# Gated delta rule beside a projection: gate rows by DMA, block transposes on VectorE, two-pass norm sums, and an inverse applied to values less kept state

## The chip, the cores and the metric

The kernel runs on one NeuronCore of a Trainium2 chip. The number that counts is the device time of one execution in microseconds (us), from launch to the last result. The engines of the core work side by side, each through its own list of instructions in order: TensorE (PE in the profile) multiplies matrices into PSUM, VectorE (DVE) and ScalarE (ACT) compute element by element, GpSimd (POOL) computes masks here and issues some transfers, SyncE (SP) issues the loads of weights. They wait for each other on semaphores.

## The reference, cut to what matters

The whole is two transformer-like blocks over 512 positions of width 2048. The first block projects the normed input and feeds a spatial gate, an attention over a memory and a *gated delta rule* with eight heads; the second block holds two more attentions. The change lies in the delta rule, the rest stays as it is. Per head, in chunks (the reference's are 64 positions long, the kernel's 128, which gives the same outputs):

```
q = l2norm(q) * 128 ** -0.5;  k = l2norm(k);  beta = sigmoid(b)
gc = cumsum(g) within the chunk;  decay[i, j] = exp(gc_i - gc_j), j <= i
a = strict_lower((k * beta) k^T * decay)
T = (I + a)^-1
value = T (v * beta);   k_cumdecay = T (k * beta * exp(gc))
attn = lower(q k^T * decay)
per chunk:  v_new = value - k_cumdecay @ state
            o     = (q * exp(gc)) @ state + attn @ v_new
            state = state * exp(gc_last) + (k * exp(gc_last - gc))^T @ v_new
out = rmsnorm(o) * silu(z)
```

## The kernel before

All weights stream through in units of 128 output columns. A unit is a gemm of 16 k tiles, and each k tile is three matmuls over 512 positions (high and low parts of weights and activations in fp32r: `mm` in `gemm`, L1161). Weights come in by SP; ACT rounds each unit to its high part (`hi`, L286, four instructions), DVE subtracts to get the low part (`lo`, L644, four instructions).

A head of the delta rule has four units: q, k, v and z, here units 0 to 3. PE's order is written out by hand in `beside` (L1380): the delta rule of head p is cut into pieces and laid between the k tiles of the four units of head h = p + 1, in a loop that runs seven times (h = 1 to 7). Head 7's delta rule lies beside the next four units (the spatial gate's). Nothing plans this at run time: each engine takes its list in order, so what stands behind a waiting instruction waits too.

In unit 0 PE makes the two 128x128 products per chunk and transposes k and v. The inverse T is then built by doubling: level k joins blocks of 2^k to blocks of 2^(k+1). XI holds the inverse, YI its transpose, ML the level's part of the matrix (masked by POOL). One level is: PE transposes XI (`level_u`, L1316; ACT copies it to YI), PE multiplies (UI, copied by ACT), PE multiplies again (`level_w`, L1333), DVE subtracts from XI (`level`, L931). Level 1 lies in unit 0, 2 and 3 in unit 1, 4 and 5 in unit 2, level 6 across into unit 3. In unit 3 the four chunks follow: `new_values`, `chunk_out`, and DVE's state update between two chunks (`states`, L947).

The norms of q and k and of the output are sums over 128 partitions: a matmul of fp32 ones with the squares (`norm_sum`, `out_sum`). The gate's cumulative sums and beta are needed along the free dimension for every head; PE makes those rows by eight instructions from columns that POOL copied (`gate_rows`).

On DVE a unit's list is: `lo` of the next weights, a level, four instructions of the convolution, one clamp, then a second level or, behind unit 2, `states`; on ACT: copies of a level, `hi`, copies, then the three instructions of a sigmoid.

Of the kernel before, what the change touches and what calls it, by code (L numbers as in the profile page):

```python
# [12 lines left out]
P = 128  # L13
S = 512
# [68 lines left out]
def build(nc, w, xT, memT, consts, negatives, params, ws_t, bs_b, rel, x1_dram, outT):  # L83
    with ExitStack() as ctx:
# [18 lines left out]
        gate = {n: sb("gate_" + n, [P, NB * DN]) for n in ("a", "t", "g", "gc", "beta", "ekd", "ebg", "egl")}  # L103
# [17 lines left out]
        GSEL, BSEL, EG, DEC, KB, AT, AI, KBG = (tl(i) for i in range(20, 28))  # L121

        NK, KDEC = DEC, tl(11)
        VB, QG, XI, YI, UI = (tl(i) for i in range(4, 9))
        ML, VN, ST, OSQ, OR = tl(9, 2), tl(12)[:, 0:P], tl(15)[:, 0:P], tl(13), tl(14)
        QA, KA, VA, VATOK, SGA = (tl(i) for i in range(4, 9))
# [26 lines left out]
        def v3(a):  # L153
# [12 lines left out]
            ab_ps ab_exp ab_ln ab_alog ab_g ab_cum ab_beta ab_e ab_fin ab_gc  # L166
# [3 lines left out]
            dn_y dn_sig dn_s dn_sq dn_ss dn_r dn_n  # L170
            sel gb eg bb kb dec_in dec_e kk at ai tp kbg m_lvl y_ps u_ps u_sb w_ps xy nk_ps nk
            vn_ps vn o_ps s_ps st o_sq o_ss o_r qg 
# [30 lines left out]
        def _(pool):  # L203
            def sel(h):

                nc.gpsimd.tensor_copy(v3(GSEL), gate_v["g"][:, :, bass.ds(h, 1)].broadcast_to([P, NB, P]))
                nc.gpsimd.tensor_copy(v3(BSEL), gate_v["beta"][:, :, bass.ds(h, 1)].broadcast_to([P, NB, P])).then_inc(sem["sel"], 1)
# [11 lines left out]
            pool.wait_ge(sem["ab_fin"], 1)  # L219

            pool.wait_ge(sem["sp_done"], GM)
            sel(0)
# [59 lines left out]
        def _(act):  # L282
# [105 lines left out]
            A(gate["ebg"][:, :], gate["gc"][:, :], ACT.Exp)  # L388
# [42 lines left out]
            def tables(h):  # L431
                act.wait_ge(sem["gb"], h + 1)
                A(EG, pb[4][:, :], ACT.Exp).then_inc(sem["eg"], 1)
                act.wait_ge(sem["dec_in"], h + 1)
                A(DEC, DEC, ACT.Exp).then_inc(sem["dec_e"], 1)

            def level(h, k):
                if k >= 2:
                    act.wait_ge(sem["y_ps"], (LEVELS - 2) * h + (k - 1))
                    A(YI, pb[4][:, :], ACT.Copy)  # L440
                act.wait_ge(sem["u_ps"], LEVELS * h + k + 1)
                n = S if k == 0 else S // 2
# [19 lines left out]
            def dn_unit(h, j, pre=none, mid1=none, mid2=none):  # L462
# [33 lines left out]
            def states(h):  # L496
                def copies():
                    negated_keys(h)
                    new_values(h)
                return copies  # L500
# [13 lines left out]
            dn_unit(0, 2, mid2=lambda: tables(0))  # L514
            dn_unit(0, 3, mid2=levels(0, 0, 1))
            with act.Fori(1, DN) as h:
# [10 lines left out]
                dn_unit(h, 3, mid2=levels(h, 0, 1))  # L527
# [113 lines left out]
        def _(dve):  # L641
# [105 lines left out]
            V.tensor_tensor(gate["ebg"][:, :], gate["ebg"][:, :], gate["beta"][:, :], ALU.mult).then_inc(sem["ab_fin"], 1)  # L747
# [77 lines left out]
            def dn_unit(h, j, pre=none, mid1=none, mid2=none):  # L825
# [25 lines left out]
                mid2()  # L851
                dve.wait_ge(sem["dn_r"], 2 * h + j + 1)
# [47 lines left out]
            def tables(h):  # L900

                dve.wait_ge(sem["bb"], h + 1)
                V.tensor_tensor(KB, KTT, pb[2][:, :], ALU.mult).then_inc(sem["kb"], 1)
                dve.wait_ge(sem["eg"], h + 1)
                for c in range(NB):
                    ins = V.tensor_scalar(blk(DEC, c), pb[4][:, c * P:(c + 1) * P],  # L906
# [13 lines left out]
            def scaled(h):  # L920
# [5 lines left out]
                V.tensor_tensor(v3(KBG), v3(pb[5][:, :]), col("ebg"), ALU.mult)  # L926
# [4 lines left out]
            def level(h, k):  # L931

                n = LEVELS * h + (k + 1)
                if k == 0:
                    dve.wait_ge(sem["m_lvl"], n)
                    V.tensor_tensor(v3(YI), chunks(C["ident"]), v3(blk(ML, 0, NB)), ALU.subtract)  # L936
                    dve.wait_ge(sem["u_sb"], n)
                    V.tensor_tensor(v3(XI), chunks(C["ident"]), v3(UI), ALU.subtract).then_inc(sem["xy"], 1)
# [8 lines left out]
            def states(h):  # L947
                for c in range(NB - 1):
# [646 lines left out]
```

## Time and profile before

| | us |
|---|---|
| median of three timed runs | 2097.53 (2096.72 to 2099.75) |
| span of the profiled execution, first to last instruction | 2095.1 |
| PE busy | 2040.7 (97%) |
| VectorE busy | 1046.9 (50%) |
| ScalarE busy | 839.5 (40%) |
| GpSimd busy | 148.7 (7%) |

The profiled execution is known by its span; the median of the timed runs lies 2.4 us above that span, which is what goes on around the first and the last instruction. The delta rule's stage takes from about 275 us to 870 us. "Busy" of PE counts pipelined matmuls whose rows overlap, so the price of a PE instruction is read from start to start, not from the length of its row. The start of a unit is the start of its first k tile's first matmul.

### The profile page before, as it was taken

To read this page: it belongs to the slowest core of one execution; us is meant where nothing else is said; L and a number is where in the kernel's file an instruction comes from. 1 tells how busy PE (TensorE), PEld (TensorE's weight loads), DVE (VectorE), ACT (ScalarE), POOL (GpSimd) and SP (SyncE) were. 2 spreads that over 40 slices of the span, in tenths; PEclk is the share of its full clock that TensorE was granted. 3 is DMA by queue.
4 is the path that set the end of the run, shared out by engine and by line. 5 is a ranking of instruction groups with operands and counts; after the bars stand their busy time and mean duration, and the time that the engine had idled before them with its cause. 6 is when DMAs were issued, how large, how long until landed. Compare 5 with 4: busy or idle time off the path is not lost.

```text
span 2095.1 us, 29149 instructions
## 1 busy us (share of the span) xinstructions
PE 2040.7 (97%) x9994; PEld 1691.0 (81%) x9994; DVE 1046.9 (50%) x1763; ACT 839.5 (40%) x1619; POOL 148.7 (7%) x163
## 2 busy tenths in 40 slices
PE   6899999999999999999999999999999999998999
PEld 5788778888888888878878888888888888887887
DVE  7754465554655465464445544444544444445332
ACT  6443343444444443452334434343433434344221
POOL 2200001210211021000100000000000000000110
PEclk9999999999999999999999999999999999999999
DMA  7222212111211111224432122222222222222432
GB/s 291 101 102 80 79 61 81 46 55 60 73 48 60 60 62 59 91 95 146 148 125 99 71 100 72 93 85 80 85 80 105 80 86 80 86 79 100 147 135 78
DMA packets 31523, 191.82 MB, mean 92 GB/s; under 512 B 3840, under 2 KB 4096, under 8 KB 11136
## 3 DMA queue, kind: packets, MB, share of 16 engines
q1 hardware_dynamic: 22608, 164.64, 21.9%
q0 software_dynamic: 5760, 18.88, 2.6%
q10 hardware_dynamic: 3120, 7.83, 1.0%
q8 instruction: 23, 0.38, 0.1%
q14 instruction: 12, 0.10, 0.0%
HBM read 182.94 MB, written 8.39 MB: 91 GB/s over the span
## 4 chain that ended last, share of the span: by engine, by line
PE 88%; DVE 7%; ACT 2%; issue 2%; DMA 1%; DVEq 0%; POOL 0%; ACTq 0%
PE gemm L1144 74%; PE pb L1144 12%; PE pb L1147 2%; DVE w_lo L650 2%; DVE scratch L936 0%; DVE scratch L918 0%; ACT w_hi L294 0%; DVE big L711 0%; DMA raw<-in_w 0%; DMA scratch<-in_memT 0%; ACT scratch L306 0%; DVE scratch L677 0%; DVE scratch L906 0%; DVE scratch L929 0%; DVE scratch L959 0%
## 5 line engine op out<-in xcount | busy, mean ns | idle before, releaser
L1144 PE MATMUL gemm<-act_lo,w_hi 128*128 128x512 f32 (+1 forms) x2640 | 984.6, 383 | 10.9 <-DVE act_lo L672 10.8
L1144 PE MATMUL gemm<-act_hi,w_hi 128*128 128x512 f32 x2384 | 963.9, 404 | 12.7 <-DVE act_lo L659 11.3
L1144 PE MATMUL gemm<-act_hi,w_lo 128*128 128x512 f32 x2384 | 932.7, 391 | 0.0
L1144 PEld LDWEIGHTS gemm<-act_lo,w_hi 128*128 128x128 f32 x2640 | 495.4, 192 | 101.7 <-issue 16.8
L1144 PEld LDWEIGHTS gemm<-act_hi,w_hi 128*128 128x128 f32 x2384 | 449.7, 189 | 105.7 <-issue 20.6
L1144 PEld LDWEIGHTS gemm<-act_hi,w_lo 128*128 128x128 f32 x2384 | 448.7, 188 | 96.0
L650 DVE TENSOR_TENSOR w_lo<-raw,w_hi 128x512 fp32r<-128x512 f32 x628 | 403.4, 705 | 238.9 <-ACT w_hi L294 237.1
L294 ACT ACTIVATE w_hi<-raw 128x512 fp32r<-128x512 f32 x628 | 343.1, 618 | 399.2 <-PE gemm L1144 394.4
L1144 PEld LDWEIGHTS pb<-scratch 128*128 128x128 f32 (+1 forms) x1440 | 191.2, 188 | 38.9 <-issue 14.2
L1144 PE MATMUL pb<-scratch 128*128 128x64 f32 (+6 forms) x1440 | 217.2, 291 | 0.0
L231 POOL TENSOR_TENSOR scratch<-scratch,cst 128x512 f32<-128x512 f32 x56 | 78.3, 1404 | 481.0 <-DVE scratch L915 288.4
L1046 DVE SCALAR_TENSOR_TENSOR scratch<-gemm,scratch 128x512 f32<-128x512 f32 x24 | 16.6, 692 | 151.9 <-PE gemm L1144 151.7
L1147 PE MATMUL pb<-cst,scratch 128*128 128x128 f32 x492 | 71.0, 275 | 19.5 <-DVE scratch L687 12.5
L1147 PEld LDWEIGHTS pb<-cst,scratch 128*128 128x128 f32 x492 | 58.7, 141 | 36.8 <-DVE scratch L687 13.5
L440 ACT ACTIVATE scratch<-pb 128x512 f32<-128x512 f32 x40 | 23.8, 594 | 124.1 <-PE pb L1147 124.1
L306 ACT ACTIVATE scratch<-pb,eps 128x512 f32<-128x512 f32 (+1 forms) x44 | 30.0, 683 | 84.0 <-PE pb L1144 84.0
L299 ACT ACTIVATE scratch<-scratch 128x512 f32<-128x512 f32 x56 | 35.1, 626 | 56.5 <-DVE scratch L1040 28.3
L564 ACT ACTIVATE scratch<-big 128x512 f32 x16 | 10.1, 632 | 117.5 <-DVE big L1002 117.5
L264 POOL DMA_DIRECT2D scratch<-in_rel x7 | 3.8, 537 | 677.0 <-DVE scratch L1093 677.0
L1002 DVE TENSOR_TENSOR big<-gemm,scratch 128x512 f32 x16 | 11.0, 689 | 73.9 <-PE gemm L1144 73.9
L1144 PE MATMUL pb<-scratch,cst 128*128 128x512 f32 (+1 forms) x74 | 37.4, 606 | 7.0 <-DVE scratch L1007 3.7
L443 ACT ACTIVATE scratch<-pb 128x256 f32<-128x256 f32 (+1 forms) x56 | 23.2, 414 | 48.2 <-PE pb L1144 26.6
(193 smaller groups left out, 1340.3 us busy)
## 6 DMA issues: line engine op xcount, KB each, us to landing
raw<-in_w SPq DMA_DIRECT2D x157, 1024.0 KB, 4.8
big<-in_xT ACTq DMA_DIRECT2D x4, 1024.0 KB, 8.5
scratch<-in_xT POOLq DMA_DIRECT2D x16, 256.0 KB, 3.1
x<-big POOLq DMA_DIRECT2D x16, 256.0 KB, 2.3
scratch<-x POOLq DMA_DIRECT2D x16, 256.0 KB, 3.9
outT<-scratch POOLq DMA_DIRECT2D x16, 256.0 KB, 3.7
scratch<-in_memT ACTq DMA_DIRECT2D x2, 1024.0 KB, 8.2
scratch<-in_rel POOLq DMA_DIRECT2D x8, 256.0 KB, 2.9
```

The lines of the kernel that those rows point to most:

```text
L231: nc.gpsimd.tensor_tensor(v3(blk(ML, NB * (k % 2), NB)), v3(AT), C[f"level{k}"].rearrange("p (c t) -> p c t", c=1).broadcast_to([P, NB, P] ...
L294: A(w_hi[slot][:, c], raw[slot][:, c], ACT.Copy).then_inc(sem["hi"], 1)
L299: st.then(A(E, SS, ACT.Exp, scale=-1.0))
L306: st.then(A(dst, src, ACT.Ln, bias=eps[:, 0:1], scale=scale))
L440: A(YI, pb[4][:, :], ACT.Copy)
L443: A(UI[:, 0:n], pb[2][:, 0:n], ACT.Copy).then_inc(sem["u_sb"], 1)
L564: A(SQ, x1, ACT.Square)
L650: V.tensor_tensor(w_lo[slot][:, c], raw[slot][:, c], w_hi[slot][:, c].bitcast(F32), ALU.subtract)\
L1002: V.tensor_tensor(big[:, bass.ds((2 * i + j) * S, S)], bank[u0 % 2][:, :], blk(XIN, NB * j, NB), ALU.add)\
L1046: V.scalar_tensor_tensor(dst, bank[slot(j)][:, :], SCALE if j == 0 else 1.0, R12, ALU.mult, ALU.mult)\
L1144: return nc.tensor.matmul(out, a, b, start=start, stop=stop, skip_group_check=skip)
L1147: return nc.tensor.transpose(out, a, C["ident"])
```

## The change

Four things change in the delta rule.

1. *Gate rows.* `gate_rows` on PE and the copies on POOL go. DVE transposes the cumulative sums and beta once (32 x 32 blocks), POOL writes them to DRAM, and per head POOL reads two rows back, each broadcast over all partitions (`rows`). The tables (KB, EG, DEC) are then built from SBUF.
2. *Inverse.* At level 0 and levels 1 to 4, where blocks are at most 32 wide, DVE's block transpose makes the other orientation; PE's transposes and ACT's copies of them stay at level 6 only.
3. *Norm sums.* The squares are written twice by ACT, once rounded to fp32r; DVE subtracts to get the low part; PE sums high and low in two fp32r passes.
4. *Values.* `negated_keys` (four products, one copy) goes. For chunks 1 to 3 PE multiplies keys by the state (`kept_keys`), DVE subtracts that from the values (VD), and one product with the inverse gives the new values.

The core of the diff:

```diff
         @block.gpsimd
+            def rows(h):
+                for j, row in enumerate((GROW, BROW)):
+                    pool.dma_start(row.rearrange("p (c t) -> p c t", t=P), rows_dram[j].rearrange("(c h) t -> h c t", h=DN)[h].partition_broadcast(P))\
+                        .then_inc(sem["rows_in"], 16)
...
             def head(h, last=False):
                 levels(h)
                 if not last:
-                    pool.wait_ge(sem["bb"], h + 1)
-                    sel(h + 1)
+                    pool.wait_ge(sem["kb"], h + 1)
+                    pool.wait_ge(sem["eg"], h + 1)
+                    pool.wait_ge(sem["dec_in"], h + 1)
+                    rows(h + 1)
...
         @block.scalar
+            def squares(hi_part, whole, src, done):
+                A(hi_part, src, ACT.Square)
+                A(whole, src, ACT.Square).then_inc(sem[done], 1)
...
             def out_norm(h):
                 act.wait_ge(sem["o_ps"], h + 1)
-                A(OSQ, pb[5][:, :], ACT.Square).then_inc(sem["o_sq"], 1)
-                rsqrt(OR, pb[0][:, :], 1.0 / P, "o_ss", h + 1, "o_r")
+                squares(OSH, OSQ, pb[5][:, :], "o_sq")
+                rsqrt(OR, pb[0][:, :], -1.0 / P, "o_ss", h + 1, "o_r")
...
                 def after_v():
+                    tables(h)
                     out_norm(p)
-                    tables(h)
...
         @block.vector
                 V.tensor_tensor(SS, Y, E, ALU.mult).then_inc(sem["dn_s"], 1)
                 mid2()
+                dve.wait_ge(sem["dn_sq"], 2 * h + j + 1)
+                V.tensor_tensor(NSL, SQ, NSH.bitcast(F32), ALU.subtract).then_inc(sem["dn_sl"], 1)
                 dve.wait_ge(sem["dn_r"], 2 * h + j + 1)
...
                 if k < LEVELS - 1:
                     V.tensor_tensor(even(XI, k), even(XI, k), packed(pb[3][:, 0:S // 2], k), ALU.subtract).then_inc(sem["xy"], 1)
+                    if k < LEVELS - 2:
+                        dve.wait_ge(sem["xy"], n)
+                        V.transpose(YI, XI).then_inc(sem["yt"], 1)
...
             def states(h):
-                for c in range(NB - 1):
+                for c in range(NB):
+                    if c:
+                        dve.wait_ge(sem["ks_ps"], (NB - 1) * h + c)
+                        V.tensor_tensor(VD, blk(VB, c), pb[3][:, P:2 * P], ALU.subtract).then_inc(sem["vd"], 1)
+                    if c == NB - 1:
+                        break
                     dve.wait_ge(sem["s_ps"], (NB - 1) * h + c + 1)
...
+            def out_low(h):
+                dve.wait_ge(sem["o_sq"], h + 1)
+                V.tensor_tensor(OSL, OSQ, OSH.bitcast(F32), ALU.subtract).then_inc(sem["o_sl"], 1)
...
+                def after_v():
+                    tables(h)
+                    out_low(p)
+                dn_unit(h, 2, lambda: level(p, 6), lambda: states(p), after_v)
...
         @block.tensor
+            def kept_keys(h, c):
+                pe.wait_ge(sem["st"], (NB - 1) * h + c)
+                mm(pb[3][:, P:2 * P], blk(KGT, c), ST).then_inc(sem["ks_ps"], 1)
...
             def out_sum(h):
-                pe.wait_ge(sem["o_sq"], h + 1)
-                mm(pb[0][:, :], C["ones"], OSQ).then_inc(sem["o_ss"], 1)
+                pe.wait_ge(sem["o_sl"], h + 1)
+                mm(pb[0][:, :], sums[:, P:2 * P], OSH, True, False)
+                mm(pb[0][:, :], sums[:, P:2 * P], OSL, False, True).then_inc(sem["o_ss"], 1)
...
-                part(3, 1, 5)
-                negated_keys(p)
-                part(3, 5, 6)
+                part(3, 1, 4)
                 for c in range(NB):
+                    if c:
+                        part(3, 2 + 3 * c, 3 + 3 * c)
+                        kept_keys(p, c)
+                        part(3, 3 + 3 * c, 4 + 3 * c)
                     new_values(p, c)
-                    part(3, 6 + 2 * c, 7 + 2 * c)
+                    part(3, 4 + 3 * c, 5 + 3 * c)
                     chunk_out(p, c)
-                    part(3, 7 + 2 * c, 8 + 2 * c)
-                if h is not None:
-                    gate_rows(h)
                 part(3, 14, 15)
                 out_sum(p)
```

On ACT, behind the copies of the new values in unit 3 (`vn_ps`), the list of a loop turn was, from the sigmoid's last instruction to the exponential of the decay table:

```order
L301 ACTIVATE scratch<-scratch 128x512 [waits act_steps]
L456 ACTIVATE scratch<-pb 128x512 [waits o_ps]
L306 ACTIVATE scratch<-pb,eps 128x512 [waits o_ss]
L307 ACTIVATE scratch<-scratch 128x512 [waits act_steps]
L433 ACTIVATE scratch<-pb 128x512 [waits gb]
L435 ACTIVATE scratch<-scratch 128x512 [waits dec_in]
```

and is in the changed kernel:

```order
L309 ACTIVATE scratch<-scratch 128x512 [waits act_steps]
L447 ACTIVATE scratch<-scratch 128x512 [waits kbg,rows_in]
L449 ACTIVATE scratch<-scratch 128x512 [waits dec_in]
L313 ACTIVATE parts<-pb 128x512 [waits o_ps]
L314 ACTIVATE scratch<-pb 128x512
L319 ACTIVATE scratch<-pb,eps 128x512 [waits o_ss]
```

The output's square stood ahead of the tables; now both squares stand behind the table's exponential, which waits for DVE (`dec_in`).

On DVE, from the sigmoid's product of unit 2 (VT) to unit 3's clamp, the changed list is this; the last row but one is new, `out_low`, and stands behind the tables:

```order
L854 TENSOR_TENSOR scratch<-scratch 128x512 [waits dn_sig]
L913 TENSOR_TENSOR scratch<-scratch 128x512 [waits dn_n]
L915 TENSOR_SCALAR scratch<-scratch,gate_gc 128x128
L919 TENSOR_TENSOR scratch<-scratch,cst 128x512 [waits dec_e]
L977 TENSOR_TENSOR parts<-scratch,parts 128x512 [waits o_sq,dve_steps]
L871 TENSOR_SCALAR scratch<-gemm 128x512 [waits unit]
```

On PE the end of unit 3 was, from the last chunk's output to the norm sum of the output, eight instructions of `gate_rows`, a k tile and the sum:

```order
L1144 MATMUL pb<-cst,scratch 128x128 [waits sel]
L1144 MATMUL pb<-cst,scratch 128x128 x3
L1147 MATMUL pb<-cst,scratch 128x128 x4
L1144 MATMUL gemm<-act_hi,w_hi 128x512
L1144 MATMUL gemm<-act_lo,w_hi 128x512
L1144 MATMUL gemm<-act_hi,w_lo 128x512
L1144 MATMUL pb<-scratch,cst 128x512 [waits o_sq]
```

and is now, from the last chunk's first product on:

```order
L1176 MATMUL pb<-scratch 128x128 [waits vd]
L1176 MATMUL gemm<-act_hi,w_hi 128x512
L1176 MATMUL gemm<-act_lo,w_hi 128x512
L1176 MATMUL gemm<-act_hi,w_lo 128x512
L1176 MATMUL pb<-scratch 128x128 [waits vn]
L1176 MATMUL pb<-scratch 128x128
L1176 MATMUL pb<-parts,sums 128x512 [waits o_sl]
L1176 MATMUL pb<-parts,sums 128x512
```

One k tile of three gemm matmuls stands between the last chunk's output and the sum as well (the rows that would repeat are left out). What `gate_rows` filled there is gone, and the sum waits for `out_low` (`o_sl`) in place of ACT's square (`o_sq`).

## Rows read from the trace of the kernel before

**Rows 1.** The page, busy us of each engine (share of the span) and instructions.

```profile
PE 2040.7 (97%) x9994; PEld 1691.0 (81%) x9994; DVE 1046.9 (50%) x1763; ACT 839.5 (40%) x1619; POOL 148.7 (7%) x163
```

**Rows 2.** Windows, units 3, 0, 1, 2: length, PE PEld DVE ACT POOL busy, PEclk, DMA.

```profile
499.04:518.28 19.24, 19.24 (x113) 15.52 (x112) 8.74 (x16) 6.88 (x15) 0.00 (x0) 1.00 0.15 55
518.28:534.28 16.00, 16.00 (x93) 13.73 (x92) 13.50 (x20) 6.80 (x13) 4.64 (x3) 1.00 0.03 4
534.28:551.70 17.42, 16.54 (x91) 13.68 (x90) 8.84 (x16) 6.95 (x13) 3.86 (x3) 1.00 0.31 117
551.70:569.43 17.73, 17.73 (x103) 15.04 (x102) 8.41 (x14) 9.07 (x18) 2.40 (x3) 1.00 0.17 59
```

**Rows 3.** PE's timeline, end of unit 3: start, length, instructions (start to start prices).

```profile
514.70 1.05 PE L1144 MATMUL pb<-cst,scratch 128*128 128x128 f32 x8
515.59 0.60 PE L1147 MATMUL pb<-cst,scratch 128*128 128x128 f32 x4
...
516.49 0.40 PE L1144 MATMUL gemm<-act_hi,w_lo 128*128 128x512 f32 x1
516.73 1.02 PE L1144 MATMUL pb<-scratch,cst 128*128 128x512 f32 x2
...
517.82 0.40 PE L1144 MATMUL gemm<-act_lo,w_hi 128*128 128x512 f32 x1
```

**Rows 4.** PE's timeline, chunks of unit 3 (an fp32 product is two records).

```profile
505.00 0.49 PE L1144 MATMUL pb<-scratch 128*128 128x128 f32 x2
...
506.03 0.60 PE L1144 MATMUL pb<-scratch 128*128 128x128 f32 x4
...
508.31 0.83 PE L1144 MATMUL pb<-scratch 128*128 128x128 f32 x6
...
509.69 0.71 PE L1144 MATMUL pb<-scratch 128*128 128x128 f32 x4
```

**Rows 5.** DVE's timeline in unit 3; in brackets the idle time before.

```profile
506.12 0.43 DVE L843 TENSOR_SCALAR scratch<-scratch 128x512 f32<-128x512 f32 x1
506.67 0.29 DVE L951 COPY scratch<-pb 128x128 f32<-128x128 f32 x1
...
515.22 0.69 DVE L847 TENSOR_TENSOR scratch<-scratch 128x512 f32<-128x512 f32 x1 [2.96 <-ACT scratch L301]
```

**Rows 6.** ACT's timeline in unit 3: the last new values, the output's square.

```profile
513.07 0.28 ACT L452 ACTIVATE scratch<-pb 128x128 f32<-128x128 f32 x1 [2.35 <-PE pb L1144]
...
515.10 0.58 ACT L456 ACTIVATE scratch<-pb 128x512 f32<-128x512 f32 x1
```

**Rows 7.** DVE's timeline, head 0: the four decay table instructions.

```profile
306.12 1.12 DVE L906 TENSOR_SCALAR scratch<-pb,gate_gc 128x128 f32<-128x128 f32 x4
```

**Rows 8.** Timelines in unit 1: PE's level 2, DVE's low parts, DVE's clamp.

```profile
536.47 1.00 PE L1144 MATMUL pb<-scratch 128*128 128x64 f32 x8
...
538.45 2.50 DVE L650 TENSOR_TENSOR w_lo<-raw,w_hi 128x512 fp32r<-128x512 f32 x4 [2.59 <-ACT w_hi L294]
...
544.66 0.43 DVE L843 TENSOR_SCALAR scratch<-scratch 128x512 f32<-128x512 f32 x1
```

**Rows 9.** DVE by line: an instruction with two SBUF inputs beside POOL's multiply.

```profile
L936 DVE TENSOR_TENSOR scratch<-cst,scratch 128x512 f32<-128x512 f32 x8 | 14.1, 1768 | 0.0
```

**Rows 10.** PE's timeline at the start of the kernel: two waits.

```profile
48.70 0.69 PE L1147 MATMUL pb<-cst,scratch 128*128 128x128 f32 x2 [5.10 <-DVE scratch L687]
68.88 0.62 PE L1147 MATMUL pb<-cst,scratch 128*128 128x128 f32 x2 [5.10 <-DVE scratch L687]
```

**Rows 11.** Windows of 0.5 us behind those waits, columns as in rows 2.

```profile
49.00:49.50 0.50, 0.50 (x4) 0.50 (x3) 0.50 (x2) 0.50 (x2) 0.00 (x0) 0.50 1.00 426
...
52.00:52.50 0.50, 0.50 (x6) 0.50 (x6) 0.50 (x3) 0.25 (x1) 0.17 (x1) 1.00 0.00 0
...
69.00:69.50 0.50, 0.50 (x3) 0.50 (x4) 0.00 (x0) 0.50 (x2) 0.50 (x1) 0.50 0.00 0
```

**Rows 12.** The page, DMA issues: KB each, median us from issue to landing.

```profile
scratch<-in_xT POOLq DMA_DIRECT2D x16, 256.0 KB, 3.1
```

More of the change, by code:

```diff
@@ L101, in build @@
         g2 = sb("g2", [P, KT])
-        gate = {n: sb("gate_" + n, [P, NB * DN]) for n in ("a", "t", "g", "gc", "beta", "ekd", "ebg", "egl")}
+        gate = {n: sb("gate_" + n, [P, NB * DN]) for n in ("a", "t", "g", "gc", "beta", "ekd", "egl")}
+        gate_rows = sb("gate_rows", [P, 2 * NB * DN])
         small = sb("small", [P, 16])
@@ L120, in build @@
         QT, KTT, VT, SZ = tl(16), tl(17), tl(18), tl(19)
-        GSEL, BSEL, EG, DEC, KB, AT, AI, KBG = (tl(i) for i in range(20, 28))
-        NK, KDEC = DEC, tl(11)
+        GROW, BROW, EG, DEC, KB, AT, AI, KGT = (tl(i) for i in range(20, 28))
+        KDEC = tl(11)
         VB, QG, XI, YI, UI = (tl(i) for i in range(4, 9))
         ML, VN, ST, OSQ, OR = tl(9, 2), tl(12)[:, 0:P], tl(15)[:, 0:P], tl(13), tl(14)
+        VD = tl(12)[:, P:2 * P]
+        NSH, NSL, OSH, OSL = (parts[:, i * S:(i + 1) * S] for i in range(4))
         QA, KA, VA, VATOK, SGA = (tl(i) for i in range(4, 9))
@@ L218, in _ @@
                 nc.gpsimd.tensor_tensor(x, x, XR, ALU.mult).then_inc(sem["x_np"], 1)
-            pool.wait_ge(sem["ab_fin"], 1)
-            pool.wait_ge(sem["sp_done"], GM)
-            sel(0)
+            pool.wait_ge(sem["rows_t"], 2)
+            for j in range(2):
+                for q in range(NB):
+                    t = slice(q * 32, (q + 1) * 32)
+                    pool.dma_start(rows_dram[j][:, t], gate_rows[t, j * 32:(j + 1) * 32]).then_inc(sem["rows_out"], 16)
+            pool.wait_ge(sem["rows_out"], 16 * 2 * NB)
+            pool.wait_ge(sem["mixed"], XA)
+            rows(0)
             def levels(h):
@@ L428, in _, with tables @@
                 st.leave(XA)
-            def tables(h):
-                act.wait_ge(sem["gb"], h + 1)
-                A(EG, pb[4][:, :], ACT.Exp).then_inc(sem["eg"], 1)
+            def tables(h, first=False):
+                act.wait_ge(sem["rows_in"], 32 * h + 32)
+                if not first:
+                    act.wait_ge(sem["kbg"], h)
+                A(EG, GROW, ACT.Exp).then_inc(sem["eg"], 1)
                 act.wait_ge(sem["dec_in"], h + 1)
@@ L513, in _ @@
                 dn_unit(0, j)
-            dn_unit(0, 2, mid2=lambda: tables(0))
-            dn_unit(0, 3, mid2=levels(0, 0, 1))
+            dn_unit(0, 2, mid2=lambda: tables(0, True))
+            dn_unit(0, 3, mid2=levels(0, 1))
             with act.Fori(1, DN) as h:
@@ L746, in _ @@
             dve.wait_ge(sem["ab_e"], 1)
-            V.tensor_tensor(gate["ebg"][:, :], gate["ebg"][:, :], gate["beta"][:, :], ALU.mult).then_inc(sem["ab_fin"], 1)
+            for j, name in enumerate(("gc", "beta")):
+                V.transpose(gate_rows[:, j * 32:(j + 1) * 32], gate[name][:, :]).then_inc(sem["rows_t"], 1)
             lo(U_V + 1, (U_V + 1) % 2)
@@ L971, in _ @@
                 dn_unit(h, 1, lambda: level(p, 4), mid2=lambda: level(p, 5))
-                dn_unit(h, 2, lambda: level(p, 6), lambda: states(p), lambda: tables(h))
+                def after_v():
+                    tables(h)
+                    out_low(p)
+                dn_unit(h, 2, lambda: level(p, 6), lambda: states(p), after_v)
                 z_of_head(h, lambda: head_out(p))
@@ L978, in _, with last_states @@
             u_unit(0, lambda: level(last, 4), lambda: level(last, 5))
-            z_unit(1, lambda: level(last, 6), lambda: states(last))
+            def last_states():
+                states(last)
+                out_low(last)
+            z_unit(1, lambda: level(last, 6), last_states)
             u_unit(1, lambda: head_out(last))
@@ L1590 @@
     x1 = nc.dram_tensor("x1", (KT, P, S), F32, kind="Internal").ap()
+    rows = nc.dram_tensor("rows", (2, NB * DN, P), F32, kind="Internal").ap()
     out = nc.dram_tensor("outT", (KT, P, S), F32, kind="ExternalOutput").ap()
-    build(nc, *args, x1, out)
+    build(nc, *args, x1, rows, out)
     r = run_bass_kernel_spmd(nc, [{f"in_{n}": a for n, a in arrays.items()}], core_ids=[0])
```

106 lines of the change are left out of this document (37 added, 69 removed).

## Prediction, written before the changed kernel ran

> **What bounds the kernel now.** I read the page's busy line first [rows 1]: PE is busy for 97% of the span, so PE's list sets the time, and an edit pays by what it takes out of that list and costs by what it makes PE wait for. Then the windows of one loop turn [rows 2]: units 3, 0, 1 and 2 take 19.24 + 16.00 + 17.42 + 17.73 = 70.39 us, at full clock, with PE idle only in unit 1 (17.42 - 16.54 = 0.88). There are seven such turns. DVE and ACT are half idle in them, but they work in chains, and a chain that PE waits for is on the path however idle its engine is. So I then read PE, DVE and ACT in order of time in unit 3, where the chunks pass the state on [rows 3 to 6], and the norm's chain in unit 1 [rows 8]. The profiled span is 2095.1; the median of the timed runs, 2097.53, is 2.4 above it. The terms below are differences within the trace, and I add them to the median.
>
> **PE work removed.** From start to start [rows 3]: four fp32 products 515.59 - 514.70 = 0.89; four transposes and two gemm steps 516.49 - 515.59 = 0.90, at 0.23 a step (516.49 to 516.73) 0.44 for the transposes; the fp32 sum with two steps 517.82 - 516.49 = 1.33, so 0.87. Two fp32r passes are two steps, 0.46, so each sum saves 0.41. Per turn: gate rows 0.89 + 0.44 = 1.33; transposes of levels 0 and 2 to 5, 5 x 0.44 = 2.20; negated keys 0.89; three sums 1.23. That is 5.65, of which 2.63 in unit 3, 0.44 in unit 0 and 1.29 in each of units 1 and 2. `kept_keys` is the old second product of `new_values`, so it adds no PE work. If nothing new were waited for, this would be a gain of some 45 us.
>
> **Unit 3: two new waits.** Times are counted from its start T (499.04).
> - The first is the start of the states. DVE's clamp ends at 506.12 + 0.43 and its first state copy runs from T+7.63 to 7.92 [rows 5]. DVE's list up to there is unchanged. PE comes earlier, since the negated keys and a k tile are gone, and its first `kept_keys` must wait for that copy, to T+8.0. The saved 0.89 and more is waited away there.
> - From there the chain per chunk is longer. Before, product pair and k tile took 1.14 ((508.31 - 506.03) / 2) and three products with a k tile 1.38 (509.69 - 508.31); one product with a k tile takes 1.03 (506.03 - 505.00) [rows 4]. Now a chunk is `kept_keys`, `new_values` and `chunk_out`, each with a k tile: 1.03 + 1.03 + 1.38 = 3.44. The subtraction on DVE in between costs at least the 0.29 of the copy [rows 5] and at most 0.69 for a whole row of it; at 0.3 it ends 0.5 + 0.3 after `kept_keys` starts, inside the 1.03. Third `kept_keys` at 8.0 + 2 x 3.44 = 14.9, last `new_values` 15.9, its copy on ACT 0.5 later (the 0.49 of that product) at T+16.4. It stood at 513.07 - 499.04 = 14.0 [rows 6].
> - The sum of the output is the second wait, and the large one. Before, ACT squared the output at once behind the sigmoid (515.10) [rows 6] while PE did the gate rows. Now sigmoid, tables and square are one chain through two engines. From the last copy: sigmoid and VT start 515.22 - 513.07 = 2.15 later [rows 5, 6]; VT and KB 0.65 each, about the 0.69 of their kind with a little overlap; four table instructions 1.12 from PSUM [rows 7], at least the 0.43 of one such row from SBUF [rows 5], I take 0.9, as the nearest row is the same instruction; the exponential 0.55 until ACT starts the next; two squares 2 x 0.58 [rows 6]; the low part 0.69. Sum 2.15 + 1.30 + 0.9 + 0.55 + 1.16 + 0.69 = 6.75, with hand-overs 6.85, so the sum can start at T+23.25. PE has only `chunk_out` and one k tile left: 15.9 + 1.03 + 1.14 = 18.1. It waits 5.15.
> - Then 0.46, a k tile and 0.1: the unit ends at T+24.5, against 19.24: **+5.25**.
>
> **Units 0 to 2.** Unit 0 loses the level 0 transposes: -0.44. By then KB, DEC and the tables are done (they were done in unit 0 before), so DVE starts it with less in front of it and the 0.88 at the second level goes; late next is nothing: I place that update about 0.7 ahead of PE. In units 1 and 2 the norm's chain becomes late. DVE's low parts start 538.45 - 536.47 = 1.98 behind PE's first level, the clamp ends 545.09 - 538.45 = 6.64 later [rows 8]; between them now stands a transpose. No row shows one: at least 0.43 (one SBUF input, 128 x 512), at most 1.77 (two SBUF inputs beside POOL [rows 9]); I take 0.69, the usual length of a 128 x 512 instruction [rows 5], since it reads one input. Behind the clamp: sigmoid 1.98, product 0.69, two squares 0.63 + 0.55, low part 0.69, hand-overs 0.1. From the unit's start: 0.69 + 1.98 + 6.64 + 0.69 + 1.98 + 0.69 + 1.18 + 0.69 + 0.1 = 14.65. PE arrives after 15 k tiles (10.3) and four level groups of 0.9 at 13.9. It waits 0.8; in unit 1 some 1.15, because the subtraction reads two SBUF inputs while POOL masks level 5 (bounds 0.69 to 1.77 [rows 9]). Unit 1: -0.88 - 1.29 + 1.15 = -1.02. Unit 2: -1.29 + 0.85 = -0.44.
>
> POOL may start its multiply at the same update as the transpose. The Trainium skill, "SBUF — State Buffer" (SBUF: two separate sides), says that GpSimd and a VectorE instruction with two SBUF inputs hold a port pair exclusively, so that the later one stands still; the 1.77 [rows 9] agrees, and by that rule unit 1's wait would be 1.35 in place of 1.15.
>
> **The clock.** PE idled twice for 5.10 us at the start of the kernel [rows 10]; behind both the granted clock was 0.50, that is 1.2 GHz, and it was back at 2.4 GHz by 52.0 in the first [rows 11]. My wait of 5.15 is of that length. About 3.2 us at half clock cost between a third (4 matmuls to 6 per half us [rows 11]) and a half, 1.05 to 1.6; gemm steps over 512 columns are near the half, so 1.5 per turn. The Trainium skill, "TensorE: Matmul & The Clock Gate" (HAM oscillation), warns that idle gaps repeated in a loop make the clock drop in every turn; these rows agree, and by it all seven turns pay.
>
> **The rest.** Head 0: two sums with a square and a subtraction more in their chains, 2 x 0.8, less its gate rows 1.33: +0.3 (bounds -2.1 to +0.8). Head 7, beside units without convolution and tables: -0.44 - 0.88 - 4 x 0.44 = -3.1, unit 3 an estimated +1.4 by the same steps without them: -1.7. The row loads hide: POOL issues them behind level 6's mask, some 7 us into unit 2, and KB runs 19 us into unit 3, 30 us later by the lengths of [rows 2]; 256 KB land in 3.1 [rows 12]. Past that cover of 27, each us would cost 7.
>
> **Sum.** Per turn 5.25 - 0.44 - 1.02 - 0.44 = +3.35, x 7 = 23.5; clock 7 x 1.5 = 10.5; rest -1.4. Together +32.6: **2130 us**. Own range 2110 to 2137: at the cheap ends (table 0.43, transpose 0.43, a product and k tile 0.83, no clock) a turn costs 2.0; at the dear ones (table 1.12, subtraction 1.77, clock 1.6) 5.8.
>
> **Rivals.**
> - *The clock stays up* (20 in 100). For it: the falls in rows 10 and 11 are but two. Then -10.5: 2120.
> - *Port contention stretches the transposes and low parts to 1.77* (12 in 100). For it: rows 9; against it: that row reads two SBUF inputs, the transpose one. Two transposes and a subtraction more lie in unit 1's chain (+1.7), one and a subtraction in unit 2's (+1.1): 7 x 2.8 = 20, so 2150.
> - *The output sum finds its operand in time* (9 in 100): faster. It needs ACT and DVE to run the tables while the chunks pass, so that the 5.15 goes and with it the clock: 2130 - 36 - 10.5 = 2083. It decides from a wait under 2 us per turn. Against it: both engines take their lists in order, and the sigmoid stands behind the last copy.
> - *Removed PE work is all there is* (3 in 100): 2097.5 - 45 - 7 x 0.88 - 1 = 2045.
> - *The rows come late*, so that the change doesn't relieve the tables (3 in 100): they move in pieces of 512 B in place of 2 KB. Against it: they would have to take 30 us, ten times the 3.1 [rows 12], before they cost 7 x 3 = 21: 2151.
>
> The forecast has 53 in 100. This kernel can be told from no change beyond 0.2% (4 us). Slower takes the forecast, the clock's, the ports' and the late rows' cases, less a little where small errors add up: 0.86; same 0.03; faster 0.11. The range 2104 to 2148 leaves out the two fast cases and part of the dear ones.
>
> **What would show it.** PE idle about 5 us before the output's sum on `o_sl`, released by DVE, seven times, and a PEclk near 0.50 behind it; unit 3 of 24 us or more; PE waiting near 2 us on the first state copy; waits near 1 us before each norm sum; no wait at level 2; DVE transposes of 0.69; row loads landing well before KB. I am wrong if the output sum's wait is under 2 us or if the inverse's levels become late.

## The result, and the profile after

The changed kernel takes 2127.79 us (median of 4 runs, 2127.03 to 2128.62), the kernel before beside it 2097.12: a ratio of 1.0144, 95% interval 1.0132 to 1.0156. It is slower, by 30.7 us; predicted were 2130 and a range of 2104 to 2148. A run's time lies 1.5 to 1.9 above its own span (2127.56 and 2126.0 here), not the 2.4 given for the kernel before, which set the span of one execution against the median of others.

The page's busy line, to be held against [rows 1]: PE has 320 instructions less and still a longer span (2126.0 against 2095.1), so its busy share falls from 97% to 95%.

```profile
PE 2016.2 (95%) x9674; PEld 1665.3 (78%) x9674; DVE 1088.8 (51%) x1844; ACT 826.6 (39%) x1594; POOL 155.1 (7%) x171
```

One loop turn in windows, units 3, 0, 1, 2 from first to last gemm step, as in [rows 2]:

```profile
430.56:455.55 24.99, 18.32 (x94) 13.74 (x92) 11.64 (x25) 8.50 (x19) 0.00 (x0) 0.91 0.12 42
455.55:471.99 16.44, 16.44 (x89) 14.12 (x88) 13.35 (x18) 4.60 (x9) 4.71 (x4) 0.94 0.10 32
471.99:488.31 16.32, 15.38 (x84) 12.88 (x82) 10.18 (x16) 6.40 (x12) 3.78 (x3) 1.00 0.26 96
488.31:505.62 17.31, 16.71 (x96) 14.16 (x94) 9.71 (x16) 8.54 (x17) 2.78 (x3) 1.00 0.36 91
```

A turn is 75.06 long against 70.39, that is 4.67 more, and seven of them are 32.7; what lies outside the seven turns, the first and the last head above all, gives back 2.0. The loss sits in unit 3 (+5.75), where PE idles for 6.67 of 24.99 us, and PEclk is below 1.00 there and in unit 0. Units 1 and 2 are shorter by 1.10 and 0.42.

PE's longest kinds of waits in the delta rule's stage (us in total, times, longest; waits of other stages stand between them): the output's low part (line 977), the norm sums' low parts (860), and the first state copy (969).

```profile
PE pb L1176 <- DVE parts L977: 36.7, 8, 5.1
PE pb L1176 <- DVE parts L860: 13.6, 16, 1.8
...
PE pb L1176 <- DVE scratch L969: 11.8, 7, 1.7
```

Unit 3 on PE, to be held against [rows 3, 4]: the first `kept_keys` behind its wait, the second, the last new values, the last chunk's output, the last gemm step before the output's sum, the sum, and gemm steps behind it.

```profile
438.37 0.49 PE L1176 MATMUL pb<-scratch 128*128 128x128 f32 x2 [1.68 <-DVE scratch L969]
...
441.71 0.49 PE L1176 MATMUL pb<-scratch 128*128 128x128 f32 x2
...
446.09 0.40 PE L1176 MATMUL pb<-scratch 128*128 128x128 f32 x2
...
447.02 0.60 PE L1176 MATMUL pb<-scratch 128*128 128x128 f32 x4
...
447.93 0.40 PE L1176 MATMUL gemm<-act_hi,w_lo 128*128 128x512 f32 x1
453.25 1.22 PE L1176 MATMUL pb<-parts,sums 128*128 128x512 f32 x2 [4.93 <-DVE parts L977]
454.27 0.63 PE L1176 MATMUL gemm<-act_hi,w_hi 128*128 128x512 f32 x1
454.69 0.63 PE L1176 MATMUL gemm<-act_lo,w_hi 128*128 128x512 f32 x1
...
457.67 0.39 PE L1176 MATMUL gemm<-act_hi,w_lo 128*128 128x512 f32 x1
457.90 0.40 PE L1176 MATMUL gemm<-act_hi,w_hi 128*128 128x512 f32 x1
```

What PE waits for from 448.32 to 453.25 is read on ACT and DVE, in order of time. ACT: the last new values' copy, the sigmoid's end, the two tables' exponentials (447, 449), and only then the output's squares (313, 314):

```profile
446.52 0.28 ACT L461 ACTIVATE scratch<-pb 128x128 f32<-128x128 f32 x1 [3.06 <-PE pb L1176]
...
448.02 0.63 ACT L309 ACTIVATE scratch<-scratch 128x512 f32<-128x512 f32 x1
448.56 0.61 ACT L447 ACTIVATE scratch<-scratch 128x512 f32<-128x512 f32 x1
450.80 0.63 ACT L449 ACTIVATE scratch<-scratch 128x512 f32<-128x512 f32 x1 [1.62 <-DVE scratch L915]
451.33 0.58 ACT L313 ACTIVATE parts<-pb 128x512 fp32r<-128x512 f32 x1
451.81 0.59 ACT L314 ACTIVATE scratch<-pb 128x512 f32<-128x512 f32 x1
```

DVE, between those: VT, KB, the decay table's four instructions, its mask, and the low part that releases PE:

```profile
448.68 0.69 DVE L854 TENSOR_TENSOR scratch<-scratch 128x512 f32<-128x512 f32 x1 [2.74 <-ACT scratch L309]
449.29 0.68 DVE L913 TENSOR_TENSOR scratch<-scratch 128x512 f32<-128x512 f32 x1
449.89 0.87 DVE L915 TENSOR_SCALAR scratch<-scratch,gate_gc 128x128 f32<-128x128 f32 x4
451.46 0.69 DVE L919 TENSOR_TENSOR scratch<-scratch,cst 128x512 f32<-128x512 f32 x1 [0.70 <-ACT scratch L449]
452.50 0.69 DVE L977 TENSOR_TENSOR parts<-scratch,parts 128x512 fp32r<-128x512 f32 x1 [0.35 <-ACT scratch L314]
```

The output stands finished in PSUM near 447.6 (447.02 + 0.60). Its square starts at 451.33, since ACT holds the sigmoid and the tables' two exponentials ahead of it in its list, and the second exponential waits 1.62 for DVE.

The granted clock in windows of 0.5 us around that wait (columns as in [rows 2]) falls while PE still idles and stays at 1.2 GHz until past 457.5, as in [rows 11]:

```profile
450.00:450.50 0.50, 0.00 (x0) 0.00 (x0) 0.50 (x4) 0.00 (x0) 0.00 (x0) 1.00 0.00 0
...
451.00:451.50 0.50, 0.00 (x0) 0.00 (x0) 0.04 (x1) 0.50 (x2) 0.00 (x0) 0.50 0.00 0
...
457.00:457.50 0.50, 0.50 (x3) 0.40 (x2) 0.36 (x2) 0.50 (x2) 0.00 (x0) 0.50 0.00 0
...
458.00:458.50 0.50, 0.50 (x4) 0.41 (x3) 0.00 (x0) 0.50 (x1) 0.00 (x0) 1.00 0.00 0
```

The same fall, of the same length, stands behind the wait in each of the seven turns, 75 us apart; the kernel before has none in this stage.

DVE's transposes of levels 1 to 4 (times, busy us, mean ns), and the loads of the rows (issues, KB, median us to landing):

```profile
L955 DVE STREAM_TRANSPOSE scratch<-scratch 128x512 f32<-128x512 f32 x32 | 22.8, 712 | 1.1
```

```profile
scratch<-rows POOLq DMA_DIRECT2D x16, 256.0 KB, 7.0
```

### The profile page after: what moved, and what is told of

It reads as the page before. It is cut to its first block, busy times and chain, and to the rows that moved or that the text cites. A ratio compares the mean times of both kernels' runs of the same rounds, so it can differ in the third digit from the quotient of the medians.

```text
span 2126.0 us, 28698 instructions
## 1 busy us (share of the span) xinstructions
PE 2016.2 (95%) x9674; PEld 1665.3 (78%) x9674; DVE 1088.8 (51%) x1844; ACT 826.6 (39%) x1594; POOL 155.1 (7%) x171
## 4 chain that ended last, share of the span: by engine, by line
PE 80%; DVE 9%; ACT 6%; issue 3%; DMA 1%; DVEq 0%; POOL 0%; ACTq 0%
PE gemm L1176 69%; PE pb L1176 10%; DVE w_lo L656 2%; DVE scratch L847 2%; PE pb L1179 1%; ACT w_hi L302 1%; DVE scratch L848 1%; DVE scratch L845 1%; ACT scratch L308 1%; ACT scratch L307 1%; ACT scratch L309 1%; ACT parts L313 1%; DVE parts L860 1%; ACT scratch L314 1%; DVE scratch L857 1%
## 5 line engine op out<-in xcount | busy, mean ns | idle before, releaser
L1176 PE MATMUL pb<-scratch 128*128 128x64 f32 (+6 forms) x1376 | 213.0, 292 | 12.3 <-DVE scratch L969 11.8
L1176 PE MATMUL pb<-parts,sums 128*128 128x512 f32 (+2 forms) x240 | 53.9, 356 | 50.3 <-DVE parts L977 36.7
L456 ACT ACTIVATE scratch<-pb 128x256 f32<-128x256 f32 x48 | 18.5, 385 | 195.0 <-PE pb L1176 195.0
L1176 PEld LDWEIGHTS pb<-parts,sums 128*128 128x128 f32 x240 | 37.3, 196 | 63.3 <-DVE parts L977 40.2
L1179 PE MATMUL pb<-cst,scratch 128*128 128x128 f32 x300 | 42.0, 276 | 12.9 <-DVE scratch L693 12.6
L1179 PEld LDWEIGHTS pb<-cst,scratch 128*128 128x128 f32 x300 | 35.6, 141 | 20.2 <-DVE scratch L693 13.6
```

What stands on the lines that cost most here:

```text
L1176: return nc.tensor.matmul(out, a, b, start=start, stop=stop, skip_group_check=skip)
L1179: return nc.tensor.transpose(out, a, C["ident"])
```

## The experiments

Times are medians; every experiment has the kernel before beside it on the same chip (2096.4 to 2097.9). The changed kernel has not: a difference from it is one of two medians on two chips, on which the kernel before differs by up to 0.8.

**1. The queue order (e1).** Only the order of three blocks changes, on ScalarE and on VectorE:

```
 def after_v():              # ScalarE          # VectorE
+    out_squares(p)                             +    out_low(p)
     tables(h)                                       tables(h)
-    out_norm(p)   # squares and root           -    out_low(p)
+    out_rsqrt(p)
```

> The changed kernel, with the output's two squares on ScalarE and its low part on VectorE put ahead of the next head's tables; the same instructions otherwise. Theory: the wait of 4.93 us before the output's sum is the queue order. Behind the sigmoid (ends 448.56 in the trace of the changed kernel) the squares then end at 449.7, the low part at 450.4, and TensorE, free at 448.32, waits 2.1; the clock then stays at 2.4 GHz, which gives back another 2.1 per turn. 7 x (2.8 + 2.1) = 34: 2093 us. Rival 1: a wait of 2.1 still drops the clock, so only 7 x 2.8 = 20: 2108. Rival 2: the tables, now 1.9 later, become what TensorE waits for at the next products, and the wait only moves: about 2125.

Measured: 2104.99, ratio to the kernel before 1.0038 (1.0025 to 1.0052), 22.8 less than the changed kernel. The waits for the low part sum to 16.8 where they were 36.7, so 19.9 of the 22.8 are the wait itself. The wait, and the clock in three windows, at 1.2 GHz in the first two and back at 2.4 GHz in the last:

```profile
447.15 1.10 PE L1183 MATMUL pb<-parts,sums 128*128 128x512 f32 x2 [2.07 <-DVE parts L984]
```

```profile
447.50:448.00 0.50, 0.50 (x2) 0.36 (x2) 0.50 (x3) 0.00 (x0) 0.00 (x0) 0.50 0.00 0
...
450.00:450.50 0.50, 0.50 (x2) 0.40 (x2) 0.50 (x1) 0.50 (x2) 0.00 (x0) 0.50 0.00 0
...
451.00:451.50 0.50, 0.50 (x4) 0.41 (x3) 0.36 (x2) 0.50 (x2) 0.00 (x0) 1.00 0.00 0
```

The wait is the order: it went down to 2.07, as expected (2.1). My expectation of 2093 failed on the clock, which the first rival had right (2108): it fell in all seven turns also behind a wait of 2.07, for a shorter stretch. By PE's rows it costs 1.6 a turn there in place of 2.0, which makes the 2.9 by which e1 gains more than its wait. The tables were not late: no new wait stands in PE's list.

**2. The clock alone (e2).** The chain that ends the wait stays, and PE is kept busy during it, in the seven turns:

```
 def out_sum(h):
+    for _ in range(16):
+        mm(pb[2][:, :], sums[:, P:2 * P], act_hi[:, 0:S])
     pe.wait_ge(sem["o_sl"], h + 1)
```

> The changed kernel, with 16 one-pass matmuls over 512 columns (16 x 0.23 = 3.7 us) issued ahead of the wait for the output's sum in each loop turn; nothing reads their results. They fit into the wait of 4.93, so the chain that ends it isn't touched. Theory: the clock's fall behind the wait is a price of its own. In one turn of the changed kernel ten matmuls from 453.25 to 457.67 took 4.42 where ten at full clock take 2.3, so 2.1 a turn: 7 x 2.1 = 14.8, 2113 us, granted clock 1.00. By the 1.5 of the prediction 2117. Rival: the half clock costs nothing since other engines set the pace there: 2128.

Measured: 2113.58, 14.2 less than the changed kernel, 2.03 a turn. The filling matmuls, what is left of the wait, and two gemm steps behind it:

```profile
446.77 3.82 PE L1176 MATMUL pb<-act_hi,sums 128*128 128x512 f32 x16
451.86 0.74 PE L1176 MATMUL pb<-parts,sums 128*128 128x512 f32 x2 [1.27 <-DVE parts L977]
452.44 0.40 PE L1176 MATMUL gemm<-act_hi,w_hi 128*128 128x512 f32 x1
452.67 0.40 PE L1176 MATMUL gemm<-act_lo,w_hi 128*128 128x512 f32 x1
```

The gemm steps are 0.23 apart again instead of 0.42, and no window of the loop shows a clock under 1.00. PE does more work and the kernel is faster: the fall of the clock is a price of its own, 14.2 of the 30.7.

**3. The first state copy (e3).** VectorE's low parts of the next weights go from the head of the unit to behind the states:

```
-    lo(u + 2, u0 % 2)        # head of the unit, j == 2
     level(p, 6); taps; clamp
     states(p)
+    lo(4 * h + (U_DN + 4), U_DN % 2)
```

> The changed kernel, with VectorE's low parts of the next weights (2.5 us) moved from the head of the unit of the states to behind the states' copies. Theory: TensorE's wait of 1.68 for the first state copy is VectorE's list, and with 2.5 less in front of it the copy runs at about T+6 instead of T+7.5; TensorE arrives 6.1 into the unit, so some 0.2 is left: 7 x 1.45 = 10, 2118 us. The whole chain moves with it, so the wait before the output's sum stays near 4.9. Rival: the first copy waits for TensorE's own product, not for VectorE's list, or the saved time is waited away at the output's sum (the wait grows by 1.45): 2128.

Measured: 2117.74, 10.0 less. The waits for the copy fall from 11.8 to 1.2, those for the output's low part stay at 36.7. The second new wait is VectorE's list too. The trace shows one thing more: behind the same wait of 4.92 the clock stays low for about half as long in three of the seven turns as in the other four, and these three are 1.1 to 1.3 shorter (72.7 us against 73.8 to 74.0, from sum to sum). So the length of a wait alone does not set what the clock behind it costs.

**4. Squares ahead of the sigmoid, all three moves together (e4).** ScalarE does `out_squares(p)` right behind the last new values, VectorE `out_low(p)` behind the states and low parts, and PE has `part(3, 14, KT); out_sum(p)`.

> The changed kernel, with the low parts of the weights behind the states, the output's squares ahead even of the sigmoid, its low part right behind the states, and its sum one gemm tile later in TensorE's list. Theory: from the last product of the chunks to the sum there are then only the two squares (1.1) and the low part (0.7), and the tile covers 0.7 more: the wait falls from 4.93 to about 0.3 to 1, the clock stays up, the first state copy's wait goes. 7 x (4.3 + 2.1 + 1.45) = 55: 2073 us, range 2065 to 2085, which is faster than the kernel before. Rival: the sigmoid and the tables, 1.2 later, are then late for the next products, which wait for the decay table: up to 1.5 a turn, 2083. Rival: the removed work was never worth what it was counted at: no better than 2097.

Measured: 2084.59 (2079.68 to 2085.09), ratio 0.9937 (0.9923 to 0.9950): faster than the kernel before, at the slow end of what I expected. The wait for the sum is down to 0.52; a new one stands at level 2, 7 times, since the tables and what follows them on VectorE are later (the first rival's mechanism in another place; VectorE works through from the tables to the row waited for with 0.70 of idle time):

```profile
441.55 0.73 PE L1188 MATMUL pb<-parts,sums 128*128 128x512 f32 x2 [0.52 <-DVE parts L988]
...
459.89 1.08 PE L1188 MATMUL pb<-scratch 128*128 128x64 f32 x8 [0.91 <-DVE scratch L963]
```

The five runs lie at 2080 and 2085; what parts them stays open.

**5 to 8. Each part alone, on the kernel before.** In each, ScalarE keeps the old order, the output's square ahead of the tables.

Gate rows by DMA (p1):

> The kernel before, with one part of the change alone: the gate rows come by DMA, and TensorE's products and transposes for them go; the output's square stays ahead of the tables. Theory: 1.33 less of TensorE a turn, and the output's sum, which stood 1.05 behind its square, now comes 1.33 earlier and waits 0.3: 8 heads, 7 x 1.0 + 1.33 = 8.5, 2089 us. Rival (the row loads come late): slower, 2105 or more. Rival (removed work is all): 8 x 1.33 = 10.6, 2087.

Two-pass sums (p2):

> The kernel before, with one part of the change alone: the norm sums and the output's sum as two one-pass matmuls, with a second square and a low part before them. Theory: 0.41 less of TensorE three times a turn, and in unit 3 a wait of 0.3, since square and low part (0.58 + 0.69) end at 516.95 where TensorE arrives at 516.73; the norm sums find their operands in time, as TensorE still has its transposes in front of them: 7 x (1.23 - 0.3) = 6.5, 2091 us. Rival: the norm sums wait 0.7 each as in the changed kernel, and the part costs: 7 x (1.23 - 0.3 - 1.4) = -3.3, 2100.

Transposes on VectorE (p3):

> The kernel before, with one part of the change alone: the inverse's transposes of levels 0 and 2 to 5 by VectorE. Theory: 5 x 0.44 less of TensorE a turn, VectorE has the time, level 2's wait of 0.88 stays: 8 x 2.2 = 17.6, 2080 us, or 2085 where the norm sums begin to wait. Rival: VectorE's transposes stand in the chain of each level, and TensorE waits for them 0.7 each: 2097.

The inverse applied behind the kept state (p4):

> The kernel before, with one part of the change alone: the kept state's product is taken off the values before the inverse is applied, one product chain per chunk, no negated keys. Theory: 0.89 less of TensorE a turn, but 1.7 waited for the first state copy, as in the changed kernel; the chain's later end is covered by the gate rows that still stand before the output's sum: 7 x 0.8 = +5.7, 2103 us. Rival (removed work is all): 8 x 0.89 = 7, 2090. Rival (the longer chain shows at the output's sum as well): +2 a turn more, 2117.

| part alone | us | ratio to before (95%) | against before |
|---|---|---|---|
| rows (p1) | 2087.91 | 0.9951 (0.9937 to 0.9965) | -9.4 |
| sums (p2) | 2099.83 | 1.0013 (1.0004 to 1.0022) | +2.5 |
| transposes (p3) | 2084.76 | 0.9939 (0.9925 to 0.9952) | -12.6 |
| inverse (p4) | 2105.43 | 1.0036 (1.0022 to 1.0050) | +8.1 |

Together they would be -11.5; with e1's order all four measure +8, and with the change's own order +30.7. So two parts pay alone and two cost alone, the sums by little. The inverse costs by the wait that was expected (1.67 for the first state copy, 11.7 in all), 8.1 where I had 5.7. The sums I had at -6.5. Before the output's sum, PE's rows of p2 show why they save next to nothing there:

```profile
446.90 0.40 PE L1164 MATMUL gemm<-act_hi,w_lo 128*128 128x512 f32 x1
447.35 0.73 PE L1164 MATMUL pb<-parts,sums 128*128 128x512 f32 x2
447.92 0.39 PE L1164 MATMUL gemm<-act_hi,w_hi 128*128 128x512 f32 x1
```

Back to back the sum would start 0.23 behind the step ahead of it and take 0.46. It starts 0.45 behind, 0.22 late, which the profile does not list as a wait, and takes 0.57. Of the 0.41 saved, 0.33 is gone. The norm sums wait as well:

```profile
PE pb L1164 <- DVE parts L859: 5.7, 9, 1.9
```

Seven of these nine are one norm sum a turn, 0.30 each. The other two, 1.89 and 1.75, are the first head's, and the last head's output sum waits 1.44; in the kernel before these three wait 0.64, 0.51 and 0.2. A turn of p2 is no longer than before (70.3 against 70.4), so what the part costs alone lies in the first and the last head, which my expectation left out.

**9. Rows and transposes together (e5)**, on the kernel before:

> The kernel before, with two parts of the change: gate rows by DMA and the inverse's transposes on VectorE; sums and inverse as before. Theory: the two parts cut TensorE's list in different units and share no wait, so their gains add: 2097.4 - 9.4 - 12.6 = 2075 us. Rival: parts lose part of their gain as soon as they stand together, since each removes work that covered a chain which the other leaves: 2080 or more.

Measured: 2067.08, ratio 0.9855 (0.9840 to 0.9870): 29.3 less than before, 7.3 more than the two gains' sum (each gain has an interval of some 3 us to either side). The level-2 waits that each part alone leaves (p1, then p3) shrink to 1.5 in all in e5, its row last:

```profile
461.54 0.63 PE L1157 MATMUL pb<-cst,scratch 128*128 128x128 f32 x4 [0.61 <-DVE scratch L952]
```

```profile
461.78 1.08 PE L1146 MATMUL pb<-scratch 128*128 128x64 f32 x8 [0.97 <-DVE scratch L941]
```

```profile
PE pb L1156 <- DVE scratch L951: 1.5, 7, 0.2
```

Theory and rival both fell: gains can add up to more than their sum when one wait needs both parts to go. PE's waits at levels 1 and 2 are 6.6 in all before, 4.8 with the rows, 8.2 with the transposes and 1.5 with both: 4.9 of the 7.3. The rest stays open, and why the level-1 update is earlier with both was not tried by itself.

**10. All parts, all chains reordered (e6)**, from e4:

```
 unit(u); taps; clamp            # VectorE, units 1 and 2
+pre()                           # level update, was ahead of the taps
 SS = Y * E
+lo(u + 2, u0 % 2)               # was at the head of the unit
 NSL = SQ - NSH
+mid2()                          # next level update, was ahead of NSL
```

ScalarE does sigmoid and squares ahead of the level's copy, and level 1's update goes ahead of `scaled`.

> All parts of the change, with the order of the run that puts the squares ahead of the sigmoid, and two more moves. In units 1 and 2 VectorE does the convolution's taps ahead of the level update and the weights' low parts behind the norm's product, and ScalarE the sigmoid and squares ahead of the level's copy; level 1's update goes ahead of the scaled keys. Theory: the norm sums' waits (0.94 and 0.59 a turn) and the wait of 0.91 at level 2 are VectorE's and ScalarE's order, not their load: 7 x 2.4 = 17 less than 2084.6: 2068 us. Rival: the low parts, moved late, make TensorE wait for weights, or the levels are late in turn: 2080 or more.

Measured: 2057.12, ratio 0.9809 (0.9796 to 0.9823). It is faster than the 2068 that I expected. The loop's waits at the norm sums and at level 2 are gone from the list, and the first head's norm sums, 1.05 and 1.76 in e4, wait 0.5 in all, which I had not counted. All norm sums together wait 13.1 less, level 2 some 6 less: 19 of the 23.2 between the two profiled spans (2078.8 and 2055.6). The rest stays open.

**11 and 12. One part undone in e6.** The old inverse (e7):

> The kernel of the last run (all parts, all order moves), with one part undone: the inverse is applied as before (negated keys, two products per new value). Theory: the part takes 0.89 of TensorE's work a turn but lengthens the chunks' chain, and in the last run the output's sum still waits 0.7 and the first state copy 0.17 a turn; undone, the work comes back and those waits go, and the two cancel: 2057 us, between 2055 and 2060. Rival: with the waits out of the way the removed work counts in full: 2057 + 7 = 2064.

Measured: 2055.82, ratio 0.9802 (0.9789 to 0.9816): as expected, no difference. The old sums (e8):

> The kernel of the run with all parts and all order moves, with one part undone: the three sums a turn are single fp32 matmuls again, without the second square and the low part. Theory: 3 x 0.41 of TensorE's work come back a turn, and the output's sum finds its operand 1.27 earlier, so its wait of 0.7 goes: 7 x (1.23 - 0.7) + 1.2 for the first head and the last = 5, 2062 us. Rival: the two-pass sums never pay, as in the run with them alone: 2055.

Measured: 2056.59, ratio 0.9806 (0.9793 to 0.9819): the rival's side, no difference from e6. Two places in e6 show why the expected 5 us do not come: a norm sum without a wait, and the output's sum.

```profile
465.64 0.62 PE L1194 MATMUL pb<-parts,sums 128*128 128x512 f32 x2
466.10 0.39 PE L1194 MATMUL gemm<-act_hi,w_hi 128*128 128x512 f32 x1
...
499.41 0.40 PE L1194 MATMUL gemm<-act_hi,w_lo 128*128 128x512 f32 x1
500.32 0.73 PE L1194 MATMUL pb<-parts,sums 128*128 128x512 f32 x2 [0.51 <-DVE parts L994]
501.00 0.47 PE L1194 MATMUL gemm<-act_hi,w_hi 128*128 128x512 f32 x1
```

The two norm sums save 0.40 each. The output's sum starts 0.91 behind the step ahead of it in place of 0.23 and then takes 0.68: 1.36 in place of the 0.86 of one fp32 sum, so it costs 0.5. By this count 0.3 a turn is left; the turns themselves differ by 0.13 (65.47 in e6, 65.60 in e8), 0.9 in seven. Outside the turns e6 is the longer one, as its whole span is 0.9 above that of e8 (2055.6 and 2054.7); a norm sum of the first head waits 0.47 there and the last head's output sum 1.37.

## Why the prediction was right, step by step

The forecast of 2130 met 2127.8, and so did its mechanism: the time lies in PE's wait before the output's sum and in the clock behind it. That the total came within 2.2 is luck in part: unit 3 was put 3.7 too high and the clock 3.5 too low.

| step | predicted | measured |
|---|---|---|
| first `kept_keys` at | T+8.0 | T+7.81 |
| chunk step | 3.44 | 3.34 |
| last new values' copy | T+16.4 | T+15.96 |
| output's sum starts | T+23.25 | T+22.69 |
| its wait | 5.15 | 4.93 |
| unit 3 without the clock | +5.25 | +4.72 |
| unit 0 without the clock | -0.44 | -0.53 |
| unit 1, unit 2 | -1.02, -0.44 | -1.10, -0.42 |
| clock, a turn | +1.5 | +2.0 |
| first and last head | -1.4 | -2.0 |

T is 430.56. "Without the clock" takes the sum as 0.58 (as at the norm sums) and the eight steps behind it at 0.23: 1.03 of the time from 453.25 falls to unit 3 and 0.97 to unit 0.

- *Unit 3's chain.* The working held from copy to sum (6.85 predicted, 6.73 measured). It came 0.5 short of the 5.25 since the sum starts 0.56 earlier: the first `kept_keys` 0.19, two chunk steps 0.2, the last copy's hand-over some 0.05, the working 0.12. The decay table took 0.87, near the 0.9 taken.
- *The clock.* Right in kind, mis-sized: 10.5 predicted, 14.2 shown by e2. I took 3.2 us at half clock from [rows 11]; here PE works at half clock from 453.25 to past 457.25. The error hides the one in unit 3 (some 7 x 0.5 each). The Trainium skill's warning, "TensorE: Matmul & The Clock Gate" (HAM oscillation), that gaps repeated in a loop drop the clock in every turn, holds here: seven turns, seven falls.
- *Units 1 and 2.* The norm sums wait 0.94 and 0.59 against 1.15 and 0.8 (the sum for unit 2 took 0.85). The transposes take 0.71 (0.69 taken), in unit 1 as elsewhere. The low part in unit 1, two SBUF inputs beside POOL's multiply, is longer, 1.02, between the bounds of 0.69 and 1.77:

```profile
485.11 0.71 DVE L955 STREAM_TRANSPOSE scratch<-scratch 128x512 f32<-128x512 f32 x1
485.96 1.02 DVE L860 TENSOR_TENSOR parts<-scratch,parts 128x512 fp32r<-128x512 f32 x1
```

```profile
485.15 1.29 POOL L238 TENSOR_TENSOR scratch<-scratch,cst 128x512 f32<-128x512 f32 x1 [6.29 <-DVE scratch L952]
```

  The rule of the Trainium skill, "SBUF — State Buffer" (SBUF: two separate sides), fits these rows: the low part, begun while POOL's multiply runs, ends late, and in unit 2 without POOL beside it takes 0.69; the transpose with its one input stays at 0.71.
- *The level-2 wait* went, but the reason given (the tables are done earlier) is not enough: with the rows alone 0.61 of it stays. It needs the transposes' part too.
- *The rivals.* The clock that stays up: refuted by the windows. Port contention on the transposes: refuted by 712 ns over 32 of them. Late rows: they take 7.0 to land where I had 3.1 as the nearest row, and nothing in PE's or DVE's waits names them. The operand in time, the one case of a gain that was argued for: false for this order, but e4 and e6 are near that case, brought about by moving the squares (its price was 2083, e4 took 2084.6 with 0.52 of the wait left).
- *The sum of removed work* (45 us) is near what e6 gains (-40), but it is not its source: e7 and e8 each put back one of two parts, some 7 and 10 us by the prediction's prices, and lose nothing. The rows and transposes alone gain 29.3 in e5, near the 28.2 of their removed work (8 x 3.53). What the new order gives without any of the parts, or with these two alone, was not run.

## What to carry to other kernels

Work taken out of the busiest engine's list is a gain only if what it covered is not the next thing waited for: here the gate rows on TensorE, and the square's place ahead of the tables, had hidden the output's chain (p4, with both, has the longer chain, though no low part behind it, and no new wait at the sum within the turns; e1, without the gate rows, waits 2.07; the changed kernel, without either, 4.93). Before removing such cover, follow the chain behind it through the lists of the other engines and put the instruction that the busy engine waits for ahead of those that nobody waits for yet; the same instructions in another order gave 2128, 2105, 2085 and 2057 us. A wait of the matrix engine in a loop is priced with the clock behind it, here 2.0 on top of 4.9 and, in e1, 1.6 on top of 2.07. Whether a part pays in the end is told by taking it out again: the two-pass sums and the new inverse are worth nothing in e6.

## What the runs showed of the hardware that was not expected

- The clock fell to 1.2 GHz in every turn also behind a wait of 2.07 (e1, which also waits 1.68 for the first state copy some 10 us earlier), for some 3.5 us; with 1.27 left of the wait and PE busy ahead of it (e2) it did not fall, nor in p4 with 1.67 a turn.
- A short wait costs more than its own length: from its start to the next matmul's, a two-pass sum takes 0.46 back to back, 0.57 or 0.58 behind a wait of 0.22 (p2) or 1.27 (e2), and 0.68 in e6, where the next unit's first step follows it.
- A row load, which writes the same four rows of 512 B into every partition, takes a median of 7.0 from issue to landing; 256 KB of the input, 2 KB for each partition, take 3.1 [rows 12]. No run parts the size of the pieces from the repeated rows as the cause.
- VectorE's transpose of a 128 x 512 fp32 tile takes 0.712, also where POOL multiplies beside it (0.711 to 0.716 over 32).
